# Final result multiplied into a gapless buffer and stored in two transfers

**Trace summary.** The page is one execution under the profiler, slowest core; times in us unless marked ns, Lnnn a source line. Parts: engine busy times, 40 slices in busy tenths (PEclk is TensorE's granted clock), DMA queues, the critical chain, the costliest instruction groups (busy, mean ns, idle before and its releaser), DMA issues. The chain is left out here.

```text
span 297.9 us, 6657 instructions; the slowest of 8 cores (294.6 to 298.1 us)
## 1 busy us (share of the span) xinstructions
PE 285.1 (96%) x2451; PEld 261.0 (88%) x2451; DVE 233.2 (78%) x546; ACT 193.4 (65%) x395; POOL 44.4 (15%) x76
## 2 busy tenths in 40 slices
PE   7899999999999999999999899999999999999980
PEld 2699888999988888898989899999999999899970
DVE  3575677889878799974798937888999979999921
ACT  3686065558378697668848106988888877787510
POOL 0000260013094240001100000100010001031310
PEclk9999999999999999999999999999999999999995
DMA  6999999999998799179498979999999999996005
GB/s 177 313 343 330 245 343 303 317 314 341 333 308 277 227 288 268 45 220 300 146 289 252 301 238 259 262 297 307 311 308 323 305 277 283 315 317 222 0 0 77
DMA packets 23631, 77.29 MB, mean 259 GB/s; under 512 B 3568, under 2 KB 5008, under 8 KB 23472
## 3 DMA queue, kind: packets, MB, share of 16 engines
q1 hardware_dynamic: 22768, 75.89, 82.8%
q10 hardware_dynamic: 544, 0.29, 0.7%
q0 software_dynamic: 288, 0.70, 0.6%
HBM read 75.59 MB, written 1.27 MB: 258 GB/s over the span
## 5 line engine op out<-in xcount | busy, mean ns | idle before, releaser
L558 ACT ACTIVATE w_hi<-w 128x1024 fp32r<-128x1024 f32 (+1 forms) x101 | 103.5, 1033 | 28.9 <-DMA w<-wall 24.7
L780 DVE TENSOR_TENSOR w_lo<-w,w_hi 128x1024 bf16<-128x1024 f32 (+1 forms) x89 | 106.7, 1213 | 1.2 <-ACT w_hi L558 0.3
L1175 PE MATMUL ps<-hl,w_hi 128*128 128x284 f32 x520 | 84.6, 304 | 1.2 <-DVE hl L772 0.9
L1175 PEld LDWEIGHTS ps<-hl,w_hi 128*128 128x128 f32 x520 | 70.7, 189 | 5.2 <-issue 3.2
L1180 PE MATMUL ps<-b,w_lo 128*128 128x142 bf16 x520 | 44.3, 226 | 0.0
L1180 PEld LDWEIGHTS ps<-b,w_lo 128*128 128x128 bf16 x520 | 32.2, 98 | 4.3
L1195 PE MATMUL ps<-a_op,w 128*128 128x142 f32 x256 | 33.5, 286 | 0.1
L1195 PEld LDWEIGHTS ps<-a_op,w 128*128 128x128 f32 x256 | 31.7, 190 | 0.4 <-issue 0.4
L567 ACT ACTIVATE tmp<-ps 128x142 f32<-128x142 f32 x60 | 17.0, 283 | 20.1 <-PE ps L1180 20.0
L1224 PE MATMUL ps<-ghl,w_hi 128*128 128x280 f32 x176 | 28.5, 303 | 0.6 <-DVE w_lo L780 0.6
L1224 PEld LDWEIGHTS ps<-ghl,w_hi 128*128 128x128 f32 x176 | 23.7, 189 | 0.7 <-DVE w_lo L780 0.7
(11 more groups left out here) (157 smaller groups left out, 402.2 us busy)
## 6 DMA issues: line engine op xcount, KB each, us to landing
w<-wall SPq DMA_DIRECT2D x128, 512.0 KB, 8.6
w<-wall SPq DMA_DIRECT2D x8, 384.0 KB, 8.2
row<-rows SPq DMA_DIRECT2D x1, 1600.0 KB, 23.6
x<-xt SPq DMA_DIRECT2D x4, 384.0 KB, 8.6
xa<-xa SPq DMA_DIRECT2D x1, 568.0 KB, 14.8
w<-ws SPq DMA_DIRECT2D x1, 512.0 KB, 23.0
tab<-tabs SPq DMA_DIRECT2D x1, 384.0 KB, 12.9
y<-u_merged_x SPq DMA_DIRECT2D x2, 140.0 KB, 4.8
```

The costliest lines, as they stand in the source:

```text
L558: act.activation(high_part(n), raw(n), ACT.Copy).then_inc(w_hi_done, 1)
L780: dve.tensor_tensor(low_part(n), raw(n), high_part(n).bitcast(F32), ALU.subtract).then_inc(w_lo_done, 1)
L1175: pe.matmul(bank(n)[:, 0:2 * NA], high_part(slot)[:, P * k:P * k + P], hl[:, k].rearrange("p h t -> p (h t)"), start=k == 0, stop=k == KT ...
```

**Timings so far.**

| what | value |
|---|---|
| median of 3 runs | 302.68 us (302.26 to 303.94) |
| the profiled execution's own time | 300.69 us |
| its span, slowest core / all cores | 298.1 us / 294.6 to 298.1 us |
| PE busy | 285.1 us (96%) |
| DVE busy | 233.2 us (78%) |
| ACT busy | 193.4 us (65%) |
| last matmul of the down projection ends (core 0) | 287.2 us |
| written to memory in the whole kernel | 1.27 MB |

**Reference program.**

```python
x = x + merged @ w_o[l]
f, conv_new = conv_ffn(rms_norm(x, ln_ffn_g[l]), w_up[l], w_conv[l], b_conv[l], w_down[l], conv_state)
x = x + f
y = rms_norm(x, ln_final_g)          # x * rsqrt(mean(x*x, -1) + EPS) * g
```

**Change tried.** The multiplication reads `x2` as before but writes into a view `y_rows` of the buffer of `pa`, taken as one flat row per partition and cut into 8 rows of 140. It runs on four tiles at a time instead of two, so there are two VectorE instructions of 128x560 instead of four of 128x280, and two transfers of 280 KB, one from each queue, instead of four of 140 KB. A partition's part of a transfer is contiguous on both sides: 2240 bytes, where it was two pieces of 560 bytes.

```diff
-Y_TILES = 2
+Y_TILES = 4
...
+        y_rows = pa[:].rearrange("p k t -> p (k t)")[:, 0:KT * NG].rearrange("p (k t) -> p k t", t=NG)
...
             for h in range(0, KT // Y_TILES, 2):
                 sp.wait_ge(y_ready, h + 1)
-                sp.dma_start(y_out[:, Y_TILES * h:Y_TILES * h + Y_TILES, :], x2[:, Y_TILES * h:Y_TILES * h + Y_TILES, 0:NG]).then_inc(y_stored, 16)
+                sp.dma_start(y_out[:, Y_TILES * h:Y_TILES * h + Y_TILES, :], y_rows[:, Y_TILES * h:Y_TILES * h + Y_TILES, :]).then_inc(y_stored, 16)
...
             for h in range(1, KT // Y_TILES, 2):
                 act.wait_ge(y_ready, h + 1)
-                act.dma_start(y_out[:, Y_TILES * h:Y_TILES * h + Y_TILES, :], x2[:, Y_TILES * h:Y_TILES * h + Y_TILES, 0:NG]).then_inc(y_stored, 16)
+                act.dma_start(y_out[:, Y_TILES * h:Y_TILES * h + Y_TILES, :], y_rows[:, Y_TILES * h:Y_TILES * h + Y_TILES, :]).then_inc(y_stored, 16)
...
             for h in range(KT // Y_TILES):
                 y = x2[:, Y_TILES * h:Y_TILES * h + Y_TILES, 0:NG]
-                dve.tensor_tensor(y, y, ps[:, value_bank, 0:NG].unsqueeze(1).broadcast_to([P, Y_TILES, NG]), ALU.mult).then_inc(y_ready, 1)
+                dve.tensor_tensor(y_rows[:, Y_TILES * h:Y_TILES * h + Y_TILES, :], y, ps[:, value_bank, 0:NG].unsqueeze(1).broadcast_to([P, Y_TILES, NG]), ALU.mult).then_inc(y_ready, 1)
```

**After the run.** The kernel now needs 1.2% less time.

With the change the kernel takes 299.43 us (median of 5 runs, 298.67 to 299.86), where the kernel before took 302.81 us beside it (median of 5, 302.26 to 303.94). The ratio is 0.9879, with a 95% interval of 0.9856 to 0.9902: about 3.7 us faster by the ratio and 3.4 us by the medians, over twice the largest gain that the prediction saw (1.5 us, on one core). In the later timings a few executions, of the kernel before and of variants alike, took 333 to 338 us with some cores at a lower granted clock, which the ratios leave out and the medians count.

What follows compares the result with a forecast made beforehand. The prediction took TensorE to bound the kernel nearly to its end, with only the final stores affected. From a gain bounded near 1.2 us it took half off: 302.7 - 0.7 = 302.0 us, range 301.0 to 303.2.

Steps and rivals of the forecast that it cites:

- largest gain that the prediction saw: Output stores at the kernel's end: with fewer, larger pieces at 295 GB/s, core 0 would land some 1.5 us sooner.
- Where the change acts: Kernel's end, behind TensorE's work: last product multiplied, stored and waited for without overlap; whole effect in the last eight us.
- The multiplications and the later start: Last product: two double-size multiplications take at most 1.52 us, perhaps 0.15 less; first store's data starts about 0.35 us later.
- The slow phase: Output transfers, core 0 at 105 GB/s: if 560-byte pieces cause it, a quarter as many of 2240 bytes end it.
- The bound on the gain: Last stores' landing: core 7, issuing last, can win at most 1.2 us (4.7 against 3.5), bounding the kernel's gain.
- Half taken off: Final stores: half of the 1.2 us bound removed for writes contending by bytes and the later start; 0.7 us counted.
- The way to the other side: Output stores: slow phase is of bytes, nothing won; later start costs 0.35 us, second transfer leaves more data; 303.1 us.

**Why the prediction was wrong: it took a store that was itself slow for the undisturbed one.**

The main cause of the gain is that no piece of the output (a contiguous run of bytes of a store) starts or ends inside a 32-byte unit of memory any more. With pieces of 576 bytes, as many as before the change, a move of all of them by 16 bytes in memory took the kernel from 298.58 to 302.18 us; a move by 32 bytes left it at 298.63, and a move of only the source rows on the chip kept it fast (ratio 0.990 to the kernel before). The 560-byte pieces of before each had one such cut end. Nothing in the prediction looks at where a piece starts or ends; that the change also took the cut ends away was luck for its forecast of a gain.

Point by point:

- **Where the change acts.** The prediction put the whole effect in the last eight microseconds, where nothing overlaps the stores. Right: the instructions ahead are the same, and from the multiplication to the end the slowest core went from 8.0 to 4.1 us.
- **The multiplications and the later start.** Two of 128x560 were to take at most as long as four of 128x280, perhaps 0.15 us less, and the first store was to go 0.35 us later. Right: 1.38 us against 1.52, and 0.77 against 0.48 us after the begin.
- **The slow phase.** It saw that core 0 fell from 295 to 105 GB/s with full DMA engines, and took it as a condition that many small pieces make it slow and a quarter as many end it. The phase did end, but the reason was another: 1024 pieces of 576 bytes on 32-byte boundaries, in the same two stores, keep about 300 GB/s nearly to their end. The number and size of the pieces is worth about 0.7 us (ratio 0.9930 against 0.9906 for 256 pieces; against the first timing of the change, 0.9879, it would be 1.5), the cut ends about 3.
- **The bound on the gain, the step that failed.** It took the store of a core that stored while few others did, landing within 3.5 us, as what an undisturbed store costs, and so core 7, at 4.7 us, could "win 1.2 us at most". That store had the same cut pieces. It ran at 290 GB/s and its data had gone by 292.6 us, but its landing came only at 294.2, some 1.5 us later. Another core of the same trace stored just as early, with nearly all data gone by 293.0, and landed 4.7 us after the issue; so storing early did not even give 3.5. After the change the interval from the last data to the landing is 0.5 us, the rate of full stretches 367 to 412 GB/s, and the landing takes 2.2 to 2.6 us after the issue with twice the bytes per store. Measured from 4.7 us, core 7 could win 2.4 and core 0, at 6.0, up to 3.8.
- **Half taken off.** The prediction took about half of its bound of 1.2 us off, for writes that would still contend by bytes and for the later start (half would leave 0.6; it counted 0.7, with no term for the start). There was no such remainder: after the change the landing takes 2.2 to 2.6 us on all eight cores.
- **The way to the other side.** It said that if the phase is one of bytes, later start and larger second store cost 0.4 us. The pieces of before in two stores did cost more: 1.0 us (ratio 1.0034). So the price was real, and larger; the pieces outweighed it.

The sum in ratios to the kernel before: two stores instead of four +0.0034; the cut ends away with the number of pieces kept, -0.0104 (in this step the pieces also grow from 560 to 576 bytes and are read from other rows); four times fewer pieces, -0.0024; together -0.0094, which is 2.8 us. Where the change was first timed it was 3.7 us (0.9879), and the two intervals overlap.

The Trainium skill, on the page "DMA: Bandwidth & Descriptors", section Specifications, asks for at least 512 bytes for the full rate and puts read-modify-write below that. By that rule neither 560 nor 576 bytes would have been slow. The measurement decides here: 576 bytes were fast or 3.6 us slower depending on 16 bytes of offset. The page "Collectives: The Full Stack", section Rules for kernel authors, asks for buffers aligned to 32 bytes to avoid read-modify-write; it speaks of collectives, and this case's plain stores agree with its number: slow at 16, fast at 32. That the chip does a read-modify-write in the slow case is not shown by any run here.

What stays open: how a cut write turns into 100 GB/s and a late landing, and how far the other cores have a part in it. In the kernel before the two cores that stored first showed hardly any slow phase (in half-microsecond stretches, full engines never moved less than 241 GB/s); with the same pieces in two stores the first core to store did show it (101 GB/s), and one that stored 0.4 us later did not. No run let one core store alone. Whether two pieces that share a unit cost more than unshared cut ends was not isolated. That the bases of the buffers stand on 32 bytes was not read anywhere; it follows from the fast runs if the unit is 32 bytes.

**What to carry to other kernels.**

For a store that the end of the kernel waits on, work out the byte address of both ends of every contiguous piece, not only its length: pad or repack the output so that each starts and ends on 32 bytes. Here 16 bytes of offset were worth 3.6 of 302 us, and 2240 bytes per piece instead of 576 about 0.7 to 1.5. And before a row is used as the undisturbed price, ask whether it has the same defect: the best store of the old kernel is no bound on a store laid out in another way.

**What the runs showed of the hardware.**

- A piece written to memory that starts or ends 16 bytes into a 32-byte unit is dear: 1024 pieces cut at both ends took 3.6 us longer than the same pieces moved by 16 bytes either way; 1024 cut at one end, 1.6 to 2.8 us longer than whole, by which run stands beside them; 256 cut at both ends, about 1.0 us against one timing of the whole pieces, with overlapping intervals, and 1.8 against the other. The DMA engines are shown as busy meanwhile (share 1.1 to 1.4 at 55 to 127 GB/s).
- On the chip's side a move of the source rows by 16 bytes left the store fast (3.0 to 3.4 us to landing). The rate of full stretches of one core was 281 to 308 GB/s with it and 303 to 337 without.
- The landing can come well after the last data: with cut pieces of 560 bytes, some 1.5 us on a core whose rate never fell, about 2.3 us on two others (data until 293.0 and 295.4, landed at 295.3 and 297.7), and in two stores 2.8 us on a core without a slow phase (293.4 and 296.2); 0.5 us with whole pieces of 2240 bytes and about 0.9 us with whole ones of 576 (data until 293.9, landed at 291.5 + 3.3 = 294.8).
- Outside slow phases the rate of full stretches rose with the piece, from 290 to 337 GB/s at 560 and 576 bytes to 367 to 412 GB/s at 2240 bytes.
